# All the transfers that cast the expert weights are issued in the attention stage of a hybrid diffusion layer

**Trace summary.** One profiled execution on the slowest core, in us unless ns is written; L12 is line 12 of the kernel. 1 busy time (PEld: TensorE's weight loads), 2 busy tenths in 40 slices (PEclk: granted clock), 3 DMA queues, 4 the chain that ended last, 5 costly groups with the idle time before them and its releaser, 6 DMA issues.

```text
span 4849.1 us, 57677 instructions; the slowest of 8 cores (4802.7 to 4849.1 us)
## 1 busy us (share of the span) xinstructions
PE 3274.6 (68%) x17829; PEld 1629.8 (34%) x18110; DVE 1750.1 (36%) x4918; ACT 1383.3 (29%) x2808; POOL 706.8 (15%) x758
## 2 busy tenths in 40 slices
PE   5675474653057676676677676215999999999990
PEld 4332232321023333333333333112444444444440
DVE  0243253342044444544444444673221222222214
ACT  0133142331044444444444443001211211112113
POOL 1011011121012112112112111001111211112000
PEclk9887687877568888888888897557999999999995
DMA  8799999999965555464554544005556556565538
GB/s 194 178 132 129 119 139 128 135 130 124 170 90 102 108 113 101 90 131 83 110 119 92 114 103 90 8 1 213 169 176 204 160 184 186 166 212 157 163 90 290
DMA packets 276489, 654.96 MB, mean 135 GB/s; under 512 B 19680, under 2 KB 152288, under 8 KB 255584
## 3 DMA queue, kind: packets, MB, share of 16 engines
q0 software_dynamic: 189984, 268.46, 41.7%
q1 hardware_dynamic: 86208, 382.80, 22.3%
HBM read 775.72 MB, written 294.39 MB: 221 GB/s over the span
## 4 chain that ended last, share of the span: by engine, by line
PE 53%; DVE 16%; issue 15%; DMA 8%; ACT 4%; POOL 2%; another core or an unknown queue 1%; DVEq 1%; SPq 0%; ACTq 0%; POOLq 0%
PE ps L122 46%; DMA s_xt<-x 3%; PE ps L784 3%; DMA s_wblk<-w_ada 2%; ACT s_hT L344 2%; DVE s_A L1427 2%; DVE s_qrot L1127 1%; PE ps L799 1%; DVE s_rt L1122 1%; DMA s_xin<-acc_s 1%; DVE s_h2f L1189 1%; DMA s_xt<-w_out 1%; ACT s_hT L940 1%; DVE s_cnt L1393 1%
## 5 line engine op out<-in xcount | busy, mean ns | idle before, releaser
L122 PE MATMUL ps<-s_w,s_hT 128*128 128x512 bf16 x2725 | 743.5, 425 | 277.7 <-ACT s_hT L344 149.9
L122 PE MATMUL ps<-s_xeT,s_wgu 128*128 128x512 bf16 x4000 | 879.0, 379 | 28.3 <-DVE s_xeT L1622 22.2
L122 PEld LDWEIGHTS ps<-s_xeT,s_wgu 128*128 128x128 bf16 x4096 | 399.6, 98 | 502.6 <-issue 23.1
L122 PEld LDWEIGHTS ps<-s_w,s_hT 128*128 128x128 bf16 x2832 | 291.9, 108 | 658.5 <-issue 442.1
L122 PE MATMUL ps<-s_wd,s_hTm 128*128 128x512 bf16 x2016 | 442.9, 379 | 19.7 <-DVE s_hTm L1626 18.0
L1626 DVE TENSOR_TENSOR s_hTm<-ps,s_sg 128x512 bf16<-128x512 f32 x256 | 177.1, 692 | 726.3 <-PE ps L122 692.7
L1000 ACT ACTIVATE s_PT<-ps 128x512 bf16<-128x512 f32 x632 | 349.4, 599 | 284.6 <-PE ps L784 284.4
L1612 ACT ACTIVATE s_sg<-ps 128x512 f32<-128x512 f32 x256 | 152.7, 597 | 719.8 <-PE ps L122 697.6
L122 PEld LDWEIGHTS ps<-s_wd,s_hTm 128*128 128x128 bf16 x2048 | 199.3, 98 | 263.3 <-issue 25.4
L1534 POOL DMA_INDIRECT acc_s<-s_ysb,s_idx_i x64 | 100.9, 1576 | 1157.9 <-DVE s_ysb L1631 1072.3
L1631 DVE TENSOR_TENSOR s_ysb<-s_ysb,s_g_bc 128x512 f32<-128x512 f32 x128 | 88.6, 692 | 385.3 <-ACT s_ysb L1599 385.3
(11 more groups left out here) (192 smaller groups left out, 4411.3 us busy)
## 6 DMA issues: line engine op xcount, KB each, us to landing
wg_s<-w_exp_gate POOLq DMA_DIRECT2D x64, 1024.0 KB, 25.1
wu_s<-w_exp_up POOLq DMA_DIRECT2D x64, 1024.0 KB, 24.6
wd_s<-w_exp_down POOLq DMA_DIRECT2D x32, 2048.0 KB, 43.9
s_wgu<-wg_s SPq DMA_DIRECT2D x64, 1024.0 KB, 6.8
s_wgu<-wu_s SPq DMA_DIRECT2D x64, 1024.0 KB, 9.4
s_wd<-wd_s SPq DMA_DIRECT2D x32, 2048.0 KB, 14.9
s_xt<-x SPq DMA_DIRECT2D x64, 512.0 KB, 10.2
s_wblk<-w_ada SPq DMA_DIRECT2D x12, 2048.0 KB, 9.4
```

The source lines that it names most:

```text
L122: inst = pe.matmul(out, l, r, start=(i == 0), stop=(i == n - 1))
```

**Timings so far.**

| | before |
|---|---|
| median of 3 runs | 4849.31 us (4846.24 to 4851.86) |
| profiled execution | 4850.21 us; span of the slowest core 4849.1 us |
| spans of the 8 cores | 4802.7 to 4849.1 us, granted clock 0.832 to 0.839 |
| TensorE busy | 3274.6 us (68%) |
| VectorE busy | 1750.1 us (36%) |
| ScalarE busy | 1383.3 us (29%) |
| GpSimd busy (issues of DMA are not counted) | 706.8 us (15%) |
| GpSimd's software DMA queue | 268.46 MB, 41.7% of 16 engines' time |
| SyncE's hardware DMA queue | 382.80 MB, 22.3% |

**Computes.**

```python
h = modulate(rmsnorm(x, norm1_g), sh1, sc1)
u_a, v_a, q, k, v, gates = split(h @ w_in)
y_a = chunk_gmlp(gelu(u_a), gelu(v_a), gmlp_ln_g, gmlp_ln_b, w_spatial, b_spatial)
y_b = window_gqa(rope_2d(q), rope_2d(k), v, k_ctx, v_ctx, attn_sink)
g_a, g_b = split(sigmoid(gates + b_merge_gate))
x = x + g1 * ((g_a * (y_a @ w_proj_a) + g_b * (y_b @ w_proj_b)) @ w_out)
h2 = modulate(rmsnorm(x, norm2_g), sh2, sc2)

# expert-choice FFN: 16 experts, each takes its top 512 tokens, D_EXPERT = 2048
xe = gather(h2, top_idx)
y = (silu(xe @ w_exp_gate) * (xe @ w_exp_up)) @ w_exp_down
x = x + g2 * scatter_add(y * top_w)
return rmsnorm(x, final_g)
```

**Patch.** The call in the gMLP stage is gone. In the attention stage the target of tile turn i is 5(i+1) in place of 160(34+i)/66. So GpSimd issues no cast in the gMLP stage, and five in each of the turns 0 to 31 of the attention stage; after turn 31 all 160 are issued. The transfers themselves, their order and the wait of the expert stage are as before.

```diff
             def stage1_pool():
                 join([pool], end0)
                 pool.wait_ge(s_bias, 8)
                 for i in range(NT + 2):
-                    pool_cast_to(int(160 * (i + 1) / 66.0))
                     t = i - 1
                     if 0 <= t < NT:
                         for h in range(2):
@@ stage2_pool @@
                 pool.wait_ge(s_c2, 80)
                 for i in range(NT + 4):
-                    pool_cast_to(int(160 * (34 + i) / 66.0))
+                    pool_cast_to(5 * (i + 1))
                     if 0 <= i - 3 < NT:
                         pool_mg(i - 3, 0)
                         pool_mg(i - 3, 1)
```

**Outcome.** The edit cost 2.3% of the run time.

With the change the kernel takes 4956.4 and 4966.5 us, where it took 4844.1 to 4851.9 us: a ratio of 1.0234 with a 95% interval of [1.021, 1.0259], so 2.3% slower.

The account below looks back on a forecast made before the run. The prediction took the gMLP stage to be bound by casting transfers filling the DMA engines, a ceiling attention would meet too: 4849 - 240 - 50 + 355 = 4914 us, predicted as 4915 us, range 4770 to 5030.

Parts of the forecast that it names:

- the bet of the prediction: Attention: all 160 casts meet the gMLP stage's full-engine ceiling, taken as 129 to 140 GB/s, so GpSimd blocks again; slower 0.70.
- strongest rival: Attention: no ceiling, casts still cost about 8.4 us, a tile fits in 51.5 us, kernel 4560 us; faster 0.25.
- The gMLP stage: gMLP stage: VectorE's 311 us wait for the bias add falls to 66 us of ordinary waits; 240 us taken off.
- The head of attention: Head of attention: weights no longer queue behind casts, w_proj_b needs about 60 us instead of 109; 50 us off.
- The growth of attention: Attention: 190 plus 68 MB at 129 to 140 GB/s take 1840 to 2000 us against 1541; grows 300 to 460, near 355.
- the two gains: gMLP stage and attention's weights: 240 us and 50 us taken off the kernel time.

**Why the prediction was right, and which term was too small.**

**The main cause, shown.** The change made the kernel 2.3% slower because the casting transfers of the attention stage need more memory traffic than the tiles leave time for. 160 casts, five to a tile, go at one in 12.4 us with the DMA engines full (issued from 996 to 2988 us), 62 us to a tile that before, with 2.4 casts in it, took about 52 us (its projection matmuls start at 1552.7 us and, 21 tiles on, at 2643.0 us); GpSimd can't get past an issue until earlier casts have drained, and its rotary products and merge sum wait behind it. Attention grew from 1712 to 2131 us, +419, and the gMLP stage and the head of attention gave back only 263 + 56 = 319 us. With half of the casts left out and the gMLP stage free of them attention took 1744 us, so the other half costs 387 us. With all 160 casts but VectorE doing GpSimd's arithmetic there it took 1849 us, and the casts still needed as long, 989 to 3002 us. So the ceiling is the transfers' own, and 282 of the 387 us (both by some 7 us more, as the stages of these two runs are cut a little earlier) go through GpSimd's standing still. The other 105 us, between slower loads and VectorE's added work, aren't parted.

**That the full engines of the gMLP stage were a ceiling that attention would meet as well: right.** This was the bet of the prediction, made from 119 to 139 GB/s with the engines full. After the change attention moves 130 GB/s. Its strongest rival was that this is no ceiling and a cast would go on costing about 8.4 us of DMA time (8.9 by the row below, 62.36 MB being 49.6 casts) as it did in attention before; it fails on the rate. From 1400 to 2400 us, the queue of GpSimd in the kernel before and after (packets, MB, share of 16 engines):

```profile
q0 software_dynamic: 51452, 62.36, 43.9%
```

```profile
q0 software_dynamic: 80709, 96.23, 89.3%
```

Before it moved 62.36 MB in 439 us of work, 142 GB/s; after, the same transfers moved 96.23 MB in 893 us, 108 GB/s. A price taken while a shared resource is half idle doesn't hold once it is full; what is shared here, and with whom, stands under "What the ceiling is".

**The gMLP stage: right, a little low.** Predicted was the loss of 240 us of waits for a GpSimd held up by issues; it lost 263. The 240 came from 311.4 us of waits read up to 1100 us, while the stage ends at 1198 us and has another stall of GpSimd in between: over the whole stage VectorE's wait for the bias add fell from 371.0 to 85.4 us, by 286. The mean clock rose from 0.77 to 0.87.

**The head of attention: right.** Predicted 50 us for weights that no longer queue behind casts; it took 88 us instead of 144, so 56.

**The growth of attention: the term that was too small.** Predicted was 355 us, below the middle (380) of its 300 to 460, from 258 MB at 129 to 140 GB/s; measured was 419. The bytes were right (190.1 + 68.1 MB on the two queues) and the rate stood at the low end: from the first turn's matmuls at 1023 us to the last issues at 2986 us are 1963 us, 131 GB/s for 258 MB. The prediction gave no reason for the 355. What would have given one: the whole gMLP stage, stalls and tiles together, moved 129 GB/s, and that mean, not the 139 of the stretches in which it computed, is the rate of a stage that stalls in turn. At 129 the sum gives 2000 - 1541 = 459 us of growth, at 131 it gives 428, and the forecast 4849 - 240 - 50 + 428 = 4987 us, with the two gains at their measured size 4958. In the total the two gains, 29 us larger than forecast, hide part of the 64 us by which the growth was too small.

**What the ceiling is.** The DMA engines are full, but neither their conversion to bf16 nor the number of packets sets the rate. Casts alone (with nothing else moving) write 109 GB/s and read 218, in all 327 GB/s on one core; plain f32 copies of the same rows alone write 163 and read 163, in all 326 GB/s; casts in an eighth of the descriptors wrote 105 GB/s beside 20 GB/s of other traffic, some 335 in all. In each case both cores of a pair do it at the same time. That is what a limit on bytes to and from memory looks like, and the kernel before shows who shares it. Two stretches of its attention stage, on core 6 and then on core 7:

```profile
1410.00:1440.00 30.00, 21.68 (x140) 10.83 (x140) 13.77 (x46) 15.31 (x33) 5.66 (x8) 0.70 1.06 109
2010.00:2030.00 20.00, 15.68 (x104) 9.47 (x103) 7.29 (x27) 10.39 (x22) 0.22 (x1) 0.87 1.17 234
```

```profile
1410.00:1440.00 30.00, 20.45 (x143) 10.39 (x141) 14.37 (x47) 15.88 (x34) 5.59 (x8) 0.72 1.05 108
2010.00:2030.00 20.00, 15.67 (x105) 6.53 (x103) 10.66 (x27) 8.04 (x18) 5.71 (x8) 0.91 0.04 7
```

In the first both have casts to move, and each gets 109 and 108 GB/s; in the second core 7 has none, and core 6 moves 234 GB/s (203 in its last 10 us, casts only, 609 with their reads). The same holds for cores 0 and 1, 2 and 3, and 4 and 5: over slices of 10 us from 1400 to 2800 us a core with full engines (over 0.95) moves 238 GB/s as a mean of 188 slices while its partner's are under 0.2 busy, and 126 (64 slices) while they are over 0.9. Cores 5 and 7, which aren't partners, move 204 GB/s each when both are full. So a pair shares about 650 GB/s (2 x 327), read and written, and what a cast costs depends on whether the other core of the pair is moving anything. The Trainium skill, page "HBM Reference", section "Specifications (TRN2)", says that two cores share about 716 GB/s, some 358 GB/s for each, and that a core streaming alone gets more. By that rule, the trace agrees: 326 to 327 GB/s with both cores at it, and 609 for the casts of a core whose partner stood still. The copies out of one 4 MB bf16 tensor, with 311 GB/s written while their queue worked, fit it too: core 0 moved 346 GB/s while core 1 moved 27 (1540 to 1560 us), and where both partners were full it was 184 GB/s each (42 slices). All this is read from kernels as they ran; no run stopped the neighbour core on purpose.

**Where the threshold lies.** Four casts a tile in attention and one a turn in the gMLP stage brought the kernel to 4666.6 us with all the work done. The gMLP stage took 732 us, as with none. Attention took 1857 us: the fifth cast a tile costs 274 us (2131 - 1857), the 1.5 before it, counted from the run with 2.5 a tile and 1744 us, only 113. At four a tile the engines are 0.86 busy, and some stalls remain.

**What to carry to other kernels.**

Background transfers have a budget in each stage: the rate of a stage whose engines are full, measured as the mean over its stalls and its work and with the other core of the pair as busy as it will be, times the stage's length, less what the stage itself moves. Moving transfers from one stage to another gains only up to that budget, and beyond it the overflow comes back through whatever the issuing engine still has to compute. So either spread the transfers over all stages in proportion to the free rate, or let them be issued by an engine for whose arithmetic nobody waits: then an overflow runs on beneath the next stage.

**What the runs showed of the hardware that was not expected.**

Longer runs made the casts harmful in a new way. With the same bytes of the casts read and written in contiguous runs eight times as long (34336 packets in the queue instead of 189984; 18.8 KB as a mean from 1400 to 2400 us instead of 1.2) the changed kernel took 5232.6 us, 276 us more than with the short ones, though the engines were only 0.63 busy in attention instead of full. Loads of 512 KB on SyncE's queue landed after 32.6 to 49.2 us instead of 11.8 to 17.2 (1600 to 2000 us). The Trainium skill, page "DMA: Bandwidth & Descriptors", section "Queues, rings and completion order", says that each engine takes the queues in turn and drains a whole packet of one before it goes to the next. By that rule a longer packet of the casts puts off each turn of a small load, and the trace agrees, as far as one run with one other length shows it.

Casts of one kind moved at 108 GB/s or at 142 GB/s while their queue was at work, when it filled 89.3% and 43.9% of the engines' time: with the partner core busy throughout, or idle for part of it (109 and 203 GB/s in the stretches above). And 32 casts of a mean 1.26 MB laid under the gMLP stage, which without casts leaves its engines 0.13 busy, changed its length by 1 us.
